# A hybrid encoder layer on eight cores: the experts' down weights are copied to bf16 in HBM ahead of the experts' stage

## The chip, the cores and the metric

The kernel runs on the 8 cores of one Trainium2 chip. All cores run the same program; two cores at a time work on the same batch element, so that each core computes a whole sequence, and no core waits for another. The metric is the device time in microseconds of the slowest core.

## The reference

```python
n = rmsnorm(h, g_mix)                                 # h: (L=4112, 1024), 16 meta tokens first
q1,q2,k1,k2,v,u = split(n @ w_in)                     # one input projection, 2048 wide
a = diff_attention(q1,q2,k1,k2,v, lam)                # 4 heads, bidirectional ALiBi
p = multiscale_pool(u) @ pool_w * pool_scale          # centred windows 2, 4, 8, 16
h = h + concat(a, p) @ w_o
# expert choice: 16 experts, each takes the 514 tokens with the largest affinity
x2 = rmsnorm(h, g_ffn);  aff = softmax(x2 @ router_w)
gate, idx = top_k(aff.T, 514);  xg = x2[idx]
hid = silu(xg @ w_gate[e]) * (xg @ w_up[e])           # (514, 2816)
h[idx] += (hid @ w_down[e]) * gate                    # (514, 1024)
return rmsnorm(h, g_final)[16:]
```

All inputs are f32. w_gate[e] and w_up[e] are 1024 x 2816, w_down[e] is 2816 x 1024: 11.5 MB each in f32, for 16 experts.

## The kernel before

Everything is written out by hand: every engine has its own instruction list, in program order, and semaphores between them. There are three blocks, with a barrier of all engines between each and the next.

**Projection.** SyncE (SP) and ScalarE (ACT) load constants, SP loads six 1 MB pieces of w_in, which DVE and ACT cast to bf16, and then the 33 token tiles of 128 rows (`xt`, 512 KB each, two buffers). Nine chunks of four tiles (the last has one) are normed, transposed and multiplied. GpSimd (POOL) only clears some buffers.

**Attention.** SP loads two pieces of w_in and four of w_o (`stgB`), then for each of nine chunks the four token tiles again, once for the norm and once for the residual, and stores the new h and the normed h (`acc0`, `acc1`, `n2d`). Between these, hundreds of steps of scores, exponentials and products run from SBUF alone, with no DMA of the kernel in them. POOL clears `QT` and then waits for the end of the stores.

**Experts.** A bisection on DVE and TensorE (PE) finds the thresholds, then come the 16 experts. An expert has 11 steps `pi`, 256 of its 2816 inner columns each. In a step PE does four units, each of 8 matmuls with gate weights and 8 with up weights (L887), and six small matmuls for the token list of the next expert (L829, L830); ACT applies silu to each unit (L1075), DVE multiplies into `hidT` (L1010). After the 11 steps PE does the down product, 220 matmuls on `Wd` and `hidT` (L906); DVE scales its result into `yt`, which POOL adds to `acc` by indirect DMAs; POOL also gathers the next expert's tokens, PE transposes them (L853) and DVE writes them to `xgT` (L957).

The weights come as f32 through a ring of four 1 MB buffers `stg`, loaded by SP in the order gate, up, down of each step (L812, L815; `n` counts the loads, 528 in all). ACT casts gate and up into `Wg` and `Wu` (three buffers each, L1044), DVE casts down into `Wd` (one buffer of 22 x 1024 columns, L1003). SP issues load `n` when the cast of load `n-4` is done. ACT's list has for each step `q` the two casts of `q` first and then the four silus of step `q-1`; a unit on PE may be at most two units ahead of its `hidT` product (`pe.wait_ge(S("hid"), u - 1)`). The first `Wd` cast of an expert waits until the down product of the expert before is done, and stands on DVE behind `yt` and `xgT`.

Of the kernel before, what the change touches and what calls it, by code (L numbers as in the profile page):

```python
# [16 lines left out]
D = 1024  # L17
# [59 lines left out]
def build(debug=False):  # L77
# [21 lines left out]
    dram = {n: din(n, s, t) for n, s, t in names}  # L99
    out = nc.dram_tensor("out", [4096, D], F32, kind="ExternalOutput").ap()  # L100
    accs = [nc.dram_tensor(f"acc{i}", [LP, 512], F32, kind="Internal").ap() for i in range(2)]
    n2d = nc.dram_tensor("n2d", [LP, D], BF16, kind="Internal").ap()

    sems = {}
# [6 lines left out]
    with ExitStack() as g:  # L111
# [30 lines left out]
        ssq = sb("ssq", [128, 1], F32, s1)  # L142
        rstd = sb("rstd", [128, 1], F32, s1)
        bank = [ps(f"bk{i}", [128, 512], F32, s1) for i in range(8)]


        with ExitStack() as sa:
# [254 lines left out]
            def pool_proj(p):  # L402
                p.memset(epsc[:], EPS).then_inc(S("epsc"), 1)
                p.memset(UT[0][:], 0.0).then_inc(S("ut0"), 1)
                p.memset(UT[1][:], 0.0).then_inc(S("ut0"), 1)
                p.wait_ge(S("poolc"), 28)
                p.memset(UT[0][:, :, 136:528], 0.0).then_inc(S("ut8"), 1)

# [22 lines left out]
        with ExitStack() as sq_:  # L431
# [296 lines left out]
            with nc.Block() as block:  # L728
                @block.tensor
                def _(e):  # L730
                    pe_attn(e)

                @block.vector
                def _(e):
                    dve_attn(e)

                @block.scalar
                def _(e):
                    act_attn(e)

                @block.gpsimd
                def _(e):
                    e.memset(QT[:], 0.0).then_inc(S("qt0"), 1)
                    for i in range(2):
                        e.wait_ge(S(f"accst{i}"), 32 * ((NT + 1 - i) // 2))
                    e.wait_ge(S("n2st"), 16 * NT)

                @block.sync
                def _(e):
                    sp_attn(e)  # L750
# [3 lines left out]
        with ExitStack() as s2:  # L754
# [34 lines left out]
            def dbank(st, half):  # L789
                return (st + 5 * half) % 7  # L790


            def casts_before(n):

                return n - n // 3, n // 3

            def sp_moe(sp):
                n = 0
                for e in range(NE):
                    wgv = w_gate[e].rearrange("(c p) n -> p c n", p=128)  # L800
                    wuv = w_up[e].rearrange("(c p) n -> p c n", p=128)
                    wdv = w_down[e].rearrange("(f p) n -> p f n", p=128)
                    for pi in range(NP):
                        for k in range(3):
                            if n >= 4:
                                a, d = casts_before(n - 3)
                                if (n - 4) % 3 == 2:
                                    sp.wait_ge(S("cast_dve"), d)
                                else:
                                    sp.wait_ge(S("cast_act"), a)  # L810
                            if k < 2:
                                sp.dma_start(out=stg[n % 4][:].rearrange("p (c n) -> p c n", c=8),  # L812
                                             in_=(wgv, wuv)[k][:, :, 256 * pi:256 * (pi + 1)]).then_inc(S(f"stg{n % 4}"), 16)
                            else:
                                sp.dma_start(out=stg[n % 4][:].rearrange("p (f n) -> p f n", f=2),  # L815
                                             in_=wdv[:, 2 * pi:2 * pi + 2, :]).then_inc(S(f"stg{n % 4}"), 16)
                            n += 1

            def pe_list(pe, e, j):

# [35 lines left out]
            def pe_moe(pe):  # L856
                for it in range(BISECT_ITERS + 1):
                    pe.wait_ge(S("cntp"), it + 1)
                    if it < BISECT_ITERS:
                        pe.matmul(B[0][:, 0:NE], lhsT=onesf[:], rhs=cntp[:], start=True, stop=True).then_inc(S("cnt"), 1)  # L860
                    else:
                        pe.matmul(B[0][:, 0:NE], lhsT=K["ltri"][:], rhs=cntp[:], start=True, stop=True).then_inc(S("cnt"), 1)
                for j in range(NT):
                    pe_list(pe, 0, j)
                pe_cv(pe, 0)
                pe_xgT(pe, 0)
                u = 0
                for e in range(NE):
                    nxt = e + 1 < NE
                    pe.wait_ge(S("xgTw"), 5 * (e + 1))  # L870
                    for pi in range(NP):
                        w = (e * NP + pi) % 3
                        for fl in range(2):
                            for half in range(2):
                                c0 = half * 257
                                bg, bu = (2 * u) % 4, (2 * u + 1) % 4
                                if u >= 2:
                                    pe.wait_ge(S("hid"), u - 1)
                                if pi == 0 and fl == 0:
                                    if e >= 1:  # L880
                                        pe.wait_ge(S("yt"), 10 * e)
                                    pe.wait_ge(S("idx"), e + 1)
                                for k, (wt, bb) in enumerate(((Wg[w], bg), (Wu[w], bu))):
                                    if fl == 0 and half == 0:
                                        pe.wait_ge(S("cast_act"), 2 * (e * NP + pi) + k + 1)
                                    for cc in range(8):
                                        t = pe.matmul(B[bb][:, 0:257], lhsT=wt[:, cc, fl * 128:(fl + 1) * 128], rhs=xgT[:, cc, c0:c0 + 257],  # L887
                                                      start=cc == 0, stop=cc == 7)
                                t.then_inc(S("gu"), 1)
                                u += 1  # L890
                        if nxt:
                            for j in range(3 * pi, 3 * pi + 3):
                                pe_list(pe, e + 1, j)
                    if nxt:
                        pe_cv(pe, e + 1)
                    pe.wait_ge(S("hid"), 44 * (e + 1))
                    pe.wait_ge(S("cast_dve"), NP * (e + 1))
                    if nxt:
                        pe.wait_ge(S("idx"), e + 2)
                        pe.wait_ge(S("cv"), 2 * (e + 1) + 2)  # L900
                    for half in range(2):
                        if half == 1:
                            pe.wait_ge(S("yt"), 10 * e + 5)
                        for f in range(NF):
                            for st, (s0, ns) in enumerate(SLOT_TILES):
                                t = pe.matmul(B[dbank(st, half)][:, :], lhsT=hidT[:, f, s0:s0 + 128], rhs=Wd[:, f, half * 512:(half + 1) * 512],  # L906
                                              start=f == 0, stop=f == NF - 1)
                        t.then_inc(S("down"), 1)
                    if nxt:
                        pe_xgT(pe, e + 1)  # L910
# [49 lines left out]
            def dve_moe(v):  # L960
# [29 lines left out]
                for e in range(NE):  # L990
# [3 lines left out]
                    for pi in range(NP):  # L994
                        q = e * NP + pi
                        if nxt:
                            for j in range(3 * pi, 3 * pi + 3):
                                dve_map(v, e + 1, j)
                        n = 3 * q + 2
                        v.wait_ge(S(f"stg{n % 4}"), 16 * (n // 4 + 1))  # L1000
                        if pi == 0 and e >= 1:
                            v.wait_ge(S("down"), 2 * e)
                        v.tensor_copy(out=Wd[:, 2 * pi:2 * pi + 2, :], in_=stg[n % 4][:].rearrange("p (f n) -> p f n", f=2)).then_inc(S("cast_dve"), 1)  # L1003
                        for fl in range(2):
                            for half in range(2):
                                v.wait_ge(S("gu"), u + 1)
# [27 lines left out]
            def act_moe(act):  # L1034
                u = 0
                for e in range(NE):
                    for pi in range(NP):
                        q = e * NP + pi
                        for k, wt in enumerate((Wg[q % 3], Wu[q % 3])):
                            n = 3 * q + k  # L1040
                            act.wait_ge(S(f"stg{n % 4}"), 16 * (n // 4 + 1))
                            if q >= 3:
                                act.wait_ge(S("gu"), 4 * (q - 2))
                            act.activation(out=wt[:, :, :], in_=stg[n % 4][:].rearrange("p (c n) -> p c n", c=8), func=AF.Copy).then_inc(S("cast_act"), 1)  # L1044
                        if q >= 1:
                            u = act_silu(act, u, q - 1)
                        if pi == 0:
                            act_cv(act, e)
# [192 lines left out]
```

## Time and profile before

| | |
|---|---|
| median of 3 runs | 5941.11 us (5921.36 to 6017.75) |
| profiled execution | 5916.3 us |
| its span, slowest of 8 cores | 5914.7 us (the others from 5843.9) |
| PE busy | 73% of the span |
| DVE, ACT busy | 42%, 40% |
| POOL busy | 6% |
| moved by DMA | 736 MB, 124 GB/s over the span |

The projection ends near 508 us, the attention near 2568 us, the experts' first gate matmul starts at 2718 us and the last down product ends at 5750 us; a final norm takes the rest. How to read it: a share of busy time is a mean over stages with different limits, so each stage has to be read by its own waits. In the views below, "idle before, releaser" is the time in which an engine stood still ahead of an instruction and what ended that. In timelines a row is a run of like instructions: start, duration, engine, line, operation, output<-input, count, and in brackets the idle time ahead.

### The profile page before, as it was taken

To read this page: it belongs to the slowest core of one execution; us is meant where nothing else is said; L and a number is where in the kernel's file an instruction comes from. 1 tells how busy PE (TensorE), PEld (TensorE's weight loads), DVE (VectorE), ACT (ScalarE), POOL (GpSimd) and SP (SyncE) were. 2 spreads that over 40 slices of the span, in tenths; PEclk is the share of its full clock that TensorE was granted. 3 is DMA by queue.
4 is the path that set the end of the run, shared out by engine and by line. 5 is a ranking of instruction groups with operands and counts; after the bars stand their busy time and mean duration, and the time that the engine had idled before them with its cause. 6 is when DMAs were issued, how large, how long until landed. Compare 5 with 4: busy or idle time off the path is not lost.

```text
span 5914.7 us, 79511 instructions; the slowest of 8 cores (5843.9 to 5914.7 us)
## 1 busy us (share of the span) xinstructions
PE 4288.8 (73%) x24302; PEld 2517.1 (43%) x24516; DVE 2501.2 (42%) x4436; ACT 2374.9 (40%) x3795; POOL 346.2 (6%) x253
## 2 busy tenths in 40 slices
PE   4654877868778687746788777878877788878770
PEld 2332333333333333334556555555556555555540
DVE  2334765747557475554223322232223323232212
ACT  2223765857557575532223322332223222332223
POOL 0000000000000000010110111001110111001110
PEclk8766987978888798767999999988898899988895
DMA  3111011010110101115667766676667666775657
GB/s 93 42 39 61 13 38 50 1 50 15 36 47 5 50 10 42 40 49 163 172 184 244 211 181 170 214 242 170 173 186 249 185 180 183 228 242 163 179 147 231
DMA packets 499159, 736.32 MB, mean 124 GB/s; under 512 B 20960, under 2 KB 394720, under 8 KB 498752
## 3 DMA queue, kind: packets, MB, share of 16 engines
q1 hardware_dynamic: 471696, 679.64, 35.1%
q0 software_dynamic: 25088, 50.55, 5.8%
q8 instruction: 215, 3.52, 0.2%
q14 instruction: 192, 1.57, 0.1%
q10 hardware_dynamic: 1968, 1.04, 0.1%
HBM read 654.73 MB, written 76.41 MB: 124 GB/s over the span
## 4 chain that ended last, share of the span: by engine, by line
PE 27%; DMA 13%; DVE 7%; issue 6%; ACT 2%; SPq 1%; DVEq 0%; ACTq 0%; POOL 0%; POOLq 0%
PE ps_B L906 13%; PE ps_B L887 12%; DMA sb_stg<-w_up 11%; DVE sb_yt L1022 1%; DMA sb_stg<-acc 1%; DVE sb_Wd L1003 1%; ACT sb_sg L1075 1%; DVE sb_Sj L935 1%; DVE sb_hidT L1010 1%; DVE sb_xgT L957 1%; DVE sb_cmpb L966 0%; SPq L812 0%; PE ps_B L853 0%; DVE sb_stg L1032 0%; PE ps_B L829 0%
## 5 line engine op out<-in xcount | busy, mean ns | idle before, releaser
L887 PE MATMUL ps_B<-sb_xgT,sb_Wg 128*128 128x257 bf16 x5632 | 842.6, 299 | 437.5 <-DVE sb_hidT L1010 406.2
L703 ACT ACTIVATE sb_PT<-sb_tmp 128x512 bf16<-128x512 f32 (+1 forms) x1606 | 947.0, 598 | 199.0 <-DVE sb_tmp L609 165.7
L1075 ACT ACTIVATE sb_sg<-ps_B 128x257 f32<-128x257 f32 x704 | 254.5, 382 | 1844.8 <-PE ps_B L887 1844.8
L609 DVE SCALAR_TENSOR_TENSOR sb_tmp<-sb_rstrip,ps_bk 128x512 f32<-128x512 f32 (+1 forms) x1342 | 816.3, 644 | 178.2 <-PE ps_bk L514 152.9
L906 PE MATMUL ps_B<-sb_Wd,sb_hidT 128*128 128x512 bf16 x3440 | 785.8, 389 | 89.6 <-DVE sb_yt L1022 59.1
L887 PEld LDWEIGHTS ps_B<-sb_xgT,sb_Wg 128*128 128x128 bf16 x5632 | 584.0, 106 | 599.8 <-issue 481.4
L887 PE MATMUL ps_B<-sb_xgT,sb_Wu 128*128 128x257 bf16 x5632 | 817.8, 293 | 0.0
L1010 DVE TENSOR_TENSOR sb_hidT<-sb_sg,ps_B 128x257 bf16<-128x257 f32 x704 | 283.9, 423 | 1250.2 <-ACT sb_sg L1075 1250.1
L523 PE MATMUL ps_bk<-sb_PT,sb_V 128*128 128x512 bf16 (+1 forms) x1573 | 591.7, 376 | 87.8 <-ACT sb_PT L703 78.4
L887 PEld LDWEIGHTS ps_B<-sb_xgT,sb_Wu 128*128 128x128 bf16 x5632 | 589.1, 105 | 116.4
L514 PE MATMUL ps_bk<-sb_QT,sb_KT 128*128 128x512 bf16 (+1 forms) x1576 | 593.7, 378 | 32.2 <-DVE sb_tmp L609 16.8
L524 PE MATMUL ps_bk<-sb_PT,sb_onesb 128*128 128x512 bf16 (+1 forms) x1532 | 578.0, 377 | 4.0 <-ACT sb_PT L703 2.3
L906 PEld LDWEIGHTS ps_B<-sb_Wd,sb_hidT 128*128 128x128 bf16 x3520 | 349.0, 100 | 522.4 <-issue 131.4
L1022 DVE TENSOR_SCALAR sb_yt<-ps_B,sb_gat 128x512 f32<-128x512 f32 (+1 forms) x160 | 107.9, 731 | 800.2 <-PE ps_B L906 800.2
L1044 ACT ACTIVATE sb_Wu<-sb_stg 128x2048 bf16<-128x2048 f32 x176 | 335.5, 1906 | 192.4 <-DMA sb_stg<-w_up 185.1
L523 PEld LDWEIGHTS ps_bk<-sb_PT,sb_V 128*128 128x128 bf16 x1606 | 158.9, 99 | 529.9 <-issue 513.0
L1044 ACT ACTIVATE sb_Wg<-sb_stg 128x2048 bf16<-128x2048 f32 x176 | 335.3, 1905 | 52.8 <-DMA sb_stg<-w_gate 47.9
L225 PE MATMUL ps_bk<-sb_identf,sb_nt 128*128 128x128 f32 x528 | 128.1, 424 | 230.5 <-DVE sb_nt L205 230.5
L1103 POOL DMA_INDIRECT acc<-sb_yt,sb_idxi x160 | 243.2, 1520 | 791.0 <-DVE sb_yt L1022 752.3
L514 PEld LDWEIGHTS ps_bk<-sb_QT,sb_KT 128*128 128x128 bf16 x1606 | 161.5, 101 | 241.0 <-issue 87.7
L935 DVE TENSOR_SCALAR sb_Sj<-sb_iota_slots,sb_pos,sb_msk 128x514 bf16<-128x514 f32 x528 | 256.5, 547 | 0.3 <-issue 0.2
L1003 DVE CAST sb_Wd<-sb_stg 128x2048 bf16<-128x2048 f32 x176 | 215.1, 1222 | 0.0
(153 smaller groups left out, 3352.6 us busy)
## 6 DMA issues: line engine op xcount, KB each, us to landing
sb_stg<-w_gate SPq DMA_DIRECT2D x176, 1024.0 KB, 7.3
sb_stg<-w_up SPq DMA_DIRECT2D x176, 1024.0 KB, 10.3
sb_stg<-w_down SPq DMA_DIRECT2D x176, 1024.0 KB, 11.1
sb_xt<-hx SPq DMA_DIRECT2D x99, 512.0 KB, 3.6
acc<-sb_stgB SPq DMA_DIRECT2D x66, 256.0 KB, 2.3
sb_stg<-acc SPq DMA_DIRECT2D x66, 256.0 KB, 3.8
out<-sb_stg SPq DMA_DIRECT2D x31, 512.0 KB, 3.0
n2d<-sb_sqj SPq DMA_DIRECT2D x33, 256.0 KB, 2.2
```

The costliest lines, as they stand in the source:

```text
L514: pe.matmul(bank[t % 3][:, 0:nq], lhsT=KT[:, mp * 2 + h // 2, kb * 128:(kb + 1) * 128], rhs=QT[:, mp * 2 + h // 2, h % 2, 0:nq], start=Tru ...
L523: pe.matmul(psO[mp][:, 0:nq], lhsT=V[:, kb, h * 128:(h + 1) * 128], rhs=PT[t % NPT][:, 0:nq], start=first, stop=last)
L524: pe.matmul(psO[2 + mp][:, 0:nq], lhsT=(onesl if kb == NT - 1 else onesb)[:, :], rhs=PT[t % NPT][:, 0:nq], start=first, stop=last).then_in ...
L609: v.scalar_tensor_tensor(out=tmp[t % NTMP][:, 0:nq], in0=strip, scalar=f, in1=bank[t % 3][:, 0:nq], op0=ALU.mult, op1=ALU.add).then_inc(S( ...
L703: act.activation(out=PT[t % NPT][:, 0:nq], in_=tmp[t % NTMP][:, 0:nq], func=AF.Exp, **kw).then_inc(S("exp"), 1)
L887: t = pe.matmul(B[bb][:, 0:257], lhsT=wt[:, cc, fl * 128:(fl + 1) * 128], rhs=xgT[:, cc, c0:c0 + 257], start=cc == 0, stop=cc == 7)
L906: t = pe.matmul(B[dbank(st, half)][:, :], lhsT=hidT[:, f, s0:s0 + 128], rhs=Wd[:, f, half * 512:(half + 1) * 512], start=f == 0, stop=f == ...
L935: v.tensor_scalar(out=Sj[j % 6][:, :], in0=K["iota_slots"][:, 0:514], scalar1=pos[:, e, j:j + 1], scalar2=msk[:, e, j:j + 1], op0=ALU.is_e ...
L1003: v.tensor_copy(out=Wd[:, 2 * pi:2 * pi + 2, :], in_=stg[n % 4][:].rearrange("p (f n) -> p f n", f=2)).then_inc(S("cast_dve"), 1)
L1010: v.tensor_tensor(out=hidT[:, 2 * pi + fl, half * 257:half * 257 + 257], in0=sg[u % 2][:, :], in1=B[(2 * u + 1) % 4][:, 0:257], op=ALU.mul ...
L1044: act.activation(out=wt[:, :, :], in_=stg[n % 4][:].rearrange("p (c n) -> p c n", c=8), func=AF.Copy).then_inc(S("cast_act"), 1)
L1075: act.activation(out=sg[u % 2][:, :], in_=B[(2 * u) % 4][:, 0:257], func=AF.Silu).then_inc(S("silu"), 1)
```

## The change

A function `pool_down`, called on POOL's queue, copies w_down to an internal bf16 array `wdb` in HBM: 176 DMAs, each of which reads a contiguous 1 MB of f32 and writes 0.5 MB of bf16, so that the DMA itself changes the type. At most six are in flight. The 22 of experts 0 and 1 are issued in the projection's block, the other 154 in the attention's. In the experts' block SP first waits for all 176; then it loads `Wd` straight from `wdb` in pieces of 0.5 MB, with no staging buffer and no cast. The ring of four `stg` now holds gate and up alone. DVE's 176 casts are gone. SP waits for the down product of the expert before at step 1, behind the gate and up loads of that step.

```diff
+        def pool_down(p, e0, e1):
+            for q in range(e0 * 11, e1 * 11):
+                if q >= 6:
+                    p.wait_ge(S(f"wdb{q % 6}"), 16 * (q // 6))
+                r = (q % 11) * 256
+                p.dma_start(out=wdb[q // 11, r:r + 256, :], in_=w_down[q // 11, r:r + 256, :]).then_inc(S(f"wdb{q % 6}"), 16)
...
                 p.memset(UT[1][:], 0.0).then_inc(S("ut0"), 1)
+                pool_down(p, 0, 2)
                 p.wait_ge(S("poolc"), 28)
...
                     e.memset(QT[:], 0.0).then_inc(S("qt0"), 1)
+                    pool_down(e, 2, NE)
...
             def sp_moe(sp):
+                for i in range(6):
+                    sp.wait_ge(S(f"wdb{i}"), 16 * ((176 + 5 - i) // 6))
...
-                        for k in range(3):
+                        for k in range(2):
                             if n >= 4:
-                                a, d = casts_before(n - 3)
-                                if (n - 4) % 3 == 2:
-                                    sp.wait_ge(S("cast_dve"), d)
-                                else:
-                                    sp.wait_ge(S("cast_act"), a)
...
+                                sp.wait_ge(S("cast_act"), n - 3)
...
+                        if pi == 1 and e >= 1:
+                            sp.wait_ge(S("down"), 2 * e)
+                        if pi >= 1:
+                            for q in ([0, 1] if pi == 1 else [pi]):
+                                sp.dma_start(out=Wd[:, 2 * q:2 * q + 2, :], in_=wdv[:, 2 * q:2 * q + 2, :]).then_inc(S(f"wd{q}"), 16)
...
-                    pe.wait_ge(S("cast_dve"), NP * (e + 1))
...
+                            if half == 0 and f % 2 == 0:
+                                pe.wait_ge(S(f"wd{f // 2}"), 16 * (e + 1))
...
-                        v.wait_ge(S(f"stg{n % 4}"), 16 * (n // 4 + 1))
-                        if pi == 0 and e >= 1:
-                            v.wait_ge(S("down"), 2 * e)
-                        v.tensor_copy(out=Wd[:, 2 * pi:2 * pi + 2, :], in_=stg[n % 4][:].rearrange("p (f n) -> p f n", f=2)).then_inc(S("cast_dve"), 1)
...
-                            n = 3 * q + k
+                            n = 2 * q + k
```

SP's queue in the middle of an expert, before: three loads a step, all into the ring (a row names engine line, operation, output<-input, shape, and the semaphores waited for).

```order
L812 DMA sb_stg<-w_gate 128x8x256 [waits s_cast_dve]
L812 DMA sb_stg<-w_up 128x8x256 [waits s_cast_act]
L815 DMA sb_stg<-w_down 128x2x1024 [waits s_cast_act]
L812 DMA sb_stg<-w_gate 128x8x256 [waits s_cast_dve]
L812 DMA sb_stg<-w_up 128x8x256 [waits s_cast_act]
L815 DMA sb_stg<-w_down 128x2x1024 [waits s_cast_act]
```

SP's queue now, from the last step of expert 0 to step 2 of expert 1.

```order
L815 DMA sb_stg2<-w_gate 128x8x256 [waits s_cast_act]
L815 DMA sb_stg3<-w_up 128x8x256 [waits s_cast_act]
L815 DMA sb_stg0<-w_gate 128x8x256 [waits s_cast_act]
L815 DMA sb_stg1<-w_up 128x8x256 [waits s_cast_act]
L822 DMA sb_Wd<-wdb 128x2x1024 [waits s_down]
L822 DMA sb_Wd<-wdb 128x2x1024
L815 DMA sb_stg2<-w_gate 128x8x256 [waits s_cast_act]
L815 DMA sb_stg3<-w_up 128x8x256 [waits s_cast_act]
L822 DMA sb_Wd<-wdb 128x2x1024
```

The ring's four buffers now cover two steps, none of its loads waits for DVE, and the loads of step 2 stand behind the wait for the down product.

POOL's queue in the projection, before.

```order
L403 MEMSET sb_epsc 128x1
L404 MEMSET sb_UT 128x2112
L405 MEMSET sb_UT 128x2112
L407 MEMSET sb_UT 128x4x392 [waits s_poolc]
L409 UNCONDITIONAL_BRANCH
```

The same place now.

```order
L413 MEMSET sb_UT 128x2112
L414 MEMSET sb_UT 128x2112
L153 DMA wdb<-w_down 16x16384 x6
L153 DMA wdb<-w_down 16x16384 [waits s_wdb0]
L153 DMA wdb<-w_down 16x16384 [waits s_wdb1]
L153 DMA wdb<-w_down 16x16384 [waits s_wdb2]
```

Copies start as soon as POOL has cleared its buffers. A copy is described as 16 runs of 16384 elements, that is 64 KB read and 32 KB written each.

## Rows read from the trace of the kernel before

**Rows 1.** The page's first part: busy time by engine

```profile
PE 4288.8 (73%) x24302; PEld 2517.1 (43%) x24516; DVE 2501.2 (42%) x4436; ACT 2374.9 (40%) x3795; POOL 346.2 (6%) x253
```

**Rows 2.** The page's slices, 148 us each: busy tenths of the DMA engines, GB/s

```profile
DMA  3111011010110101115667766676667666775657
GB/s 93 42 39 61 13 38 50 1 50 15 36 47 5 50 10 42 40 49 163 172 184 244 211 181 170 214 242 170 173 186 249 185 180 183 228 242 163 179 147 231
```

**Rows 3.** The page's costliest groups: busy us, mean ns, then idle before and releaser

```profile
L887 PE MATMUL ps_B<-sb_xgT,sb_Wg 128*128 128x257 bf16 x5632 | 842.6, 299 | 437.5 <-DVE sb_hidT L1010 406.2
...
L1044 ACT ACTIVATE sb_Wu<-sb_stg 128x2048 bf16<-128x2048 f32 x176 | 335.5, 1906 | 192.4 <-DMA sb_stg<-w_up 185.1
...
L1044 ACT ACTIVATE sb_Wg<-sb_stg 128x2048 bf16<-128x2048 f32 x176 | 335.3, 1905 | 52.8 <-DMA sb_stg<-w_gate 47.9
...
L1003 DVE CAST sb_Wd<-sb_stg 128x2048 bf16<-128x2048 f32 x176 | 215.1, 1222 | 0.0
```

**Rows 4.** Timeline of ACT: gate casts of step 2 or 1 of some experts

```profile
2728.38 1.90 ACT L1044 ACTIVATE sb_Wg<-sb_stg 128x2048 bf16<-128x2048 f32 x1
...
3225.88 1.89 ACT L1044 ACTIVATE sb_Wg<-sb_stg 128x2048 bf16<-128x2048 f32 x1
...
3303.27 1.91 ACT L1044 ACTIVATE sb_Wg<-sb_stg 128x2048 bf16<-128x2048 f32 x1 [1.22 <-DMA sb_stg<-w_gate]
...
3415.65 1.89 ACT L1044 ACTIVATE sb_Wg<-sb_stg 128x2048 bf16<-128x2048 f32 x1
...
5592.44 1.90 ACT L1044 ACTIVATE sb_Wg<-sb_stg 128x2048 bf16<-128x2048 f32 x1
```

**Rows 5.** Timeline of ACT and PE in steps 3 and 4 of expert 3

```profile
3316.35 1.90 ACT L1044 ACTIVATE sb_Wg<-sb_stg 128x2048 bf16<-128x2048 f32 x1
...
3321.01 1.04 PE L887 MATMUL ps_B<-sb_xgT,sb_Wg 128*128 128x257 bf16 x8 [0.89 <-DVE sb_hidT L1010]
...
3325.38 1.91 ACT L1044 ACTIVATE sb_Wg<-sb_stg 128x2048 bf16<-128x2048 f32 x1
...
3329.40 1.91 ACT L1044 ACTIVATE sb_Wu<-sb_stg 128x2048 bf16<-128x2048 f32 x1 [2.11 <-DMA sb_stg<-w_up]
...
3332.26 1.88 PE L887 MATMUL ps_B<-sb_xgT,sb_Wg 128*128 128x257 bf16 x8 [3.36 <-DVE sb_hidT L1010]
```

**Rows 6.** Timeline of DVE and SP where expert 3 begins

```profile
3281.76 3.37 DVE L1022 TENSOR_SCALAR sb_yt<-ps_B,sb_gat 2x512 f32<-2x512 f32 x5 [24.23 <-PE ps_B L906]
...
3295.54 0.37 SPq L812 DMA_DIRECT2D sb_stg<-w_gate  x1
```

**Rows 7.** DMA queues, 3310 to 3400 us: packets, MB, share of 16 engines

```profile
q1 hardware_dynamic: 18652, 25.00, 87.0%
```

**Rows 8.** The same, 510 to 531 us: w_o loads alone, rows of 1 KB

```profile
q1 hardware_dynamic: 5150, 5.20, 80.5%
```

**Rows 9.** The same, 130 to 480 us: loads of hx, rows of 4 KB

```profile
q1 hardware_dynamic: 3312, 12.06, 10.0%
```

**Rows 10.** The same, 3252 to 3282 us: POOL's adding DMAs alone, rows of 2 KB

```profile
q0 software_dynamic: 608, 1.05, 27.8%
```

**Rows 11.** The same, 0 to 60 us: constants, w_in, first tiles

```profile
q1 hardware_dynamic: 9448, 9.84, 57.7%
```

**Rows 12.** Waits from 0 to 130 us: total, times, longest

```profile
PE ps_bk L225 <- DVE sb_nt L205: 63.4, 8, 48.1
```

**Rows 13.** Timeline of SP where attention starts: the loads of w_o

```profile
515.97 15.54 SPq L461 DMA_DIRECT2D sb_stgB<-w_o  x4
```

**Rows 14.** Line L514: durations min/median/max ns, first and last start

```profile
L514 PE MATMUL ps_bk<-sb_QT,sb_KT x1576: 216/378/634, 566.0 to 2568.2; 128*128 128x512 bf16 x178, 128*128 128x128 bf16 x19
```

**Rows 15.** Timeline at the end of the first attention chunk, and the second's norm

```profile
739.45 0.39 SPq L476 DMA_DIRECT2D sb_xt<-hx  x1
...
746.83 1.29 DVE L620 TENSOR_TENSOR sb_stgB<-ps_bk,sb_xt 128x512 f32<-128x512 f32 x2
...
777.30 1.06 ACT L190 ACTIVATE sb_sqj<-sb_xt 128x1024 bf16<-128x1024 f32 x1 [2.72 <-DMA sb_xt<-hx]
```

More of the change, by code:

```diff
@@ L101, in build @@
     accs = [nc.dram_tensor(f"acc{i}", [LP, 512], F32, kind="Internal").ap() for i in range(2)]
+    wdb = nc.dram_tensor("wdb", [NE, FF, D], BF16, kind="Internal").ap()
     n2d = nc.dram_tensor("n2d", [LP, D], BF16, kind="Internal").ap()
@@ L790, in dbank @@
                 return (st + 5 * half) % 7
-            def casts_before(n):
-                return n - n // 3, n // 3
             def sp_moe(sp):
+                for i in range(6):
+                    sp.wait_ge(S(f"wdb{i}"), 16 * ((176 + 5 - i) // 6))
                 n = 0
@@ L801, in sp_moe @@
                     wuv = w_up[e].rearrange("(c p) n -> p c n", p=128)
-                    wdv = w_down[e].rearrange("(f p) n -> p f n", p=128)
+                    wdv = wdb[e].rearrange("(f p) n -> p f n", p=128)
                     for pi in range(NP):
-                        for k in range(3):
+                        for k in range(2):
                             if n >= 4:
-                                a, d = casts_before(n - 3)
-                                if (n - 4) % 3 == 2:
-                                    sp.wait_ge(S("cast_dve"), d)
-                                else:
-                                    sp.wait_ge(S("cast_act"), a)
[L811 to L816, printed above, removed]
-                            n += 1
+                                sp.wait_ge(S("cast_act"), n - 3)
+                            sp.dma_start(out=stg[n % 4][:].rearrange("p (c n) -> p c n", c=8),
+                                         in_=(wgv, wuv)[k][:, :, 256 * pi:256 * (pi + 1)]).then_inc(S(f"stg{n % 4}"), 16)
+                            n += 1
+                        if pi == 1 and e >= 1:
[3 more added lines that the diff above has]
+                                sp.dma_start(out=Wd[:, 2 * q:2 * q + 2, :], in_=wdv[:, 2 * q:2 * q + 2, :]).then_inc(S(f"wd{q}"), 16)
             def pe_list(pe, e, j):
@@ L998, in dve_moe @@
                                 dve_map(v, e + 1, j)
-                        n = 3 * q + 2
-                        v.wait_ge(S(f"stg{n % 4}"), 16 * (n // 4 + 1))
-                        if pi == 0 and e >= 1:
-                            v.wait_ge(S("down"), 2 * e)
-                        v.tensor_copy(out=Wd[:, 2 * pi:2 * pi + 2, :], in_=stg[n % 4][:].rearrange("p (f n) -> p f n", f=2)).then_inc(S("cast_dve"), 1)
                         for fl in range(2):
```

## The prediction

> **What bounds the kernel now.** I first read the share of busy time [rows 1]: PE is busy 73% of the span, POOL 6%, so POOL's queue is free to issue. The slices [rows 2] split the program into two unlike parts. Up to slice 18, projection and attention, the DMA engines are busy one tenth of the time. From there on, with the experts, they are busy six or seven tenths, a mean over down products with hardly any traffic and gate/up steps that are nearly full: between 3310 and 3400 us SP's queue alone takes 87% of the 16 engines at 25.00 MB in 90 us, 278 GB/s [rows 7].
>
> Who waits there? The groups say that PE stood idle 406.2 us ahead of L887 for `hidT`, and ACT 185.1 us ahead of its up casts and 47.9 us ahead of its gate casts for the weight loads, 233 us together [rows 3]. The timeline joins the two. In a step without a load wait PE stands still 0.89 us, and the step, from gate cast to gate cast, takes 3325.38 - 3316.35 = 9.03 us; in the next one the up cast waits 2.11 us for its load, the silus stand behind it on ACT, and PE waits 3.36 us [rows 5]. The 0.89 us are what is left when no load is late: two casts of 1.9 us ahead of the silus against a PE that may be only two units ahead. The slow first matmuls behind the longer wait (1.88 us for eight in place of 1.04) come on top.
>
> So in gate/up steps the loads set the pace. From step 2 of expert 0 to step 2 of expert 15 it is (5592.44 - 2728.38) / 15 = 190.9 us an expert. The one interval with the down product in it takes 3303.27 - 3225.88 = 77.4 us [rows 4]; the other ten take 113.5 us, 11.35 us each (here 3415.65 - 3303.27 = 112.4). Against 9.03 that is 2.3 us a step.
>
> **What the change gives in the experts' stage.** The cost of a row on one DMA engine: 1 KB rows 0.805 x 21 us x 16 / 5150 = 52.5 ns [rows 8]; rows of mostly 4 KB 0.100 x 350 x 16 / 3312 = 169 ns [rows 9]. A step had 128 rows of 1 KB and 16 of 4 KB on each engine: 6.7 + 2.7 = 9.4 us. It keeps the 128 and gets 16 rows of 2 KB, which nothing here shows alone; between 52.5 and 169 I take 95 ns: 6.7 + 1.5 = 8.2 us (bounds 7.6 and 9.4). That is less than PE's 9.03, where it was more: before, 9.4 us at 87% use is 10.8 us. At 87% use the new step would be 9.4 us. The ring helps too: four buffers for two loads a step let SP issue two steps ahead, and no load waits for DVE. I take 9.3 us a step: ten steps 93, a gain of 20.5 us an expert, 307 us for 15. The last expert adds some 10. **Gain 315 us**. The bounds: at 9.03 us all the way 23.2 x 15 + 15 = 363; with the 16 rows at no gain beyond their queueing, 10 us a step, 13.5 x 15 + 5 = 208.
>
> The moved wait: SP now stops at step 1 for the down product, and the gate load of step 2 is behind it and two `Wd` loads of 0.5 MB. Before, the same load waited for the `Wd` cast, which DVE reached only behind `yt` and `xgT`: issued at 3295.54, while DVE began the last `yt` at 3281.76, the end of the down product [rows 6]. It is now issued some 13 us earlier, and is cast no earlier than 3303.27: over 20 us for 1 + 1 + 1 MB. POOL's adding DMAs run at the same time (608 x 219 ns / 16, 8 us of all engines, from 0.278 x 30 x 16 / 608) [rows 10]. Nothing is lost there, and I count no gain. DVE's 176 casts of 1222 ns, 215 us [rows 3], had no idle time ahead of them and lie beside PE's matmuls: nothing. `Wd` now arrives a step at a time well ahead of the down product: nothing. SP's wait for all copies at the stage's start is covered by the bisection; if the copies end in attention's block it is zero.
>
> **What the copies cost.** One copy moves 64 KB on each engine. Priced by bytes read at the 4 KB rows' rate, 169 ns for 3.64 KB, it is 3.0 us; by the adding rows, the only ones here in which a DMA does arithmetic, 219 ns for 1.73 KB, it is 8.3 us. A copy is one read and one write, nearer to the plain row, but writes HBM as well: I take 5 us. The 154 copies of the attention then take 770 us out of 508 to 2568; at 8.3 us 1280; they fit until 13 us a copy. In the score phases they meet no traffic of the kernel. They do elsewhere:
> - Projection's start. PE first runs at 48.1 us [rows 12], and until then everything hangs on loads: 0.577 x 60 = 35 us of all engines are SP's [rows 11]. If queues share time evenly, this doubles: +35 to +50. The most is all 22 copies ahead of it, 22 x 3.0 to 8.3 = 66 to 183. I take 50.
> - Attention's start. The first score is at 566.0, 58 us behind the first load [rows 14], and SP takes until 531.5 to issue the w_o loads [rows 13]. These cost 5150 x 52.5 ns / 16 = 17 us for 5.2 MB, 21 for the 6.3, and the tiles 6. Shared evenly: +30.
> - Chunk ends. At each there are four tile loads for the norm, two at a time, on the path (ACT waits 2.72 us for one), and four residual loads with some 3.7 us to spare (issued at 739.45, about 3.7 us for its 512 KB, used at 746.83) [rows 15]. A tile load at half speed takes 3 to 4 us more: 4 x 4 and 4 x 3 make near 30 us a chunk end. Chunks are (2568.2 - 566.0) / 8.3 = 240 us apart, so copies over 770 us meet three: +90.
>
> **Loss 170 us** (bounds 80 and 600). Sum against the profiled execution: 5916.3 - 315 + 170 = 5771. The median of the runs lies 25 us above the profiled one, so I predict 5796, called **5795 us**. About 2% is what a measurement of this kernel can tell from no change; that line is at 5822.
>
> **Where a rule speaks against it.** All rows of before that share an engine are 4 KB or less, so the trace doesn't show what a run of 64 KB does to rows queued behind it. The Trainium skill (DMA: Bandwidth & Descriptors, Queues, rings and completion order) says that each DMA engine goes round-robin between its queues packet by packet, and finishes a whole packet first. By that rule a row of SP waits for a whole piece of a copy, however long that is, and not for an even share of time; its result is the first rival. The same page (SDMA does more than copy) puts the arithmetic unit's limit at 2048 elements; a copy would then go in pieces of 8 KB, an estimate of 0.4 to 1.0 us each by the rates above, and the loss would lie near 270 us.
>
> **The rivals.**
> 1. *SP's rows wait for whole pieces of copies: slower.* Place: the start of attention. An engine has 384 rows of 1 KB of w_in and w_o to bring, and 32 of 4 KB. If each 4 KB of them lets one 64 KB piece pass, 128 pieces pass before the first score, 3.0 to 8.3 us each; at 4 us 512 us, and 88 us in the projection with its 22. Loss 600, and 5941 - 315 + 600 = 6226. It decides from the point where 150 pieces cost the gain: 2.1 us a piece. For it: the runs of 64 KB in the order. Against it: that a run of 64 KB is moved without a break is an assumption, and no row here has one.
> 2. *The runs are cut, and SP's rows wait for a whole short piece each: no change.* With an eighth of a run, 0.6 us a piece: 128 x 0.6 = 75 at attention's start, all 22 copies ahead in the projection 105, chunk ends 90: loss 270, 5896.
> 3. *The weight loads stay the bound*: 10.3 us a step, gain 160, loss 170: 5950.
> 4. *The copies don't fit*: at over 13 us each they lengthen the attention, at 16 us by 154 x 3 = 460 us, and with the first two losses of 80: 6165. The adding row's 8.3 us speaks against it.
>
> **Chances.** Forecast 0.50, with its own range 5660 to 5840; rival 1 0.20; rival 2 0.17; rival 3 0.08; rival 4 0.05. The low end takes the full gain of 363 and a loss of 80: 5658. The high end reaches rival 1 at 4 us a piece: 6230; above it lie its dearer half and a copy that doesn't fit. Faster by over 2%: 0.49, the forecast's case with a small part of it lost to under 2% and a small part of rival 2 won. Within 2% (5822 to 6060): 0.27. Slower: 0.24.
>
> **What would show it.** In the profile after: ACT's waits ahead of L1044 near 30 us in place of 233; gate cast to gate cast 9.0 to 9.5 us; PE's idle ahead of L887 near 1 us a step; DMA queue 0 with 176 copies whose time gives 3.0 to 8.3 us each. PE's first matmul at 80 to 100 us in place of 48, first score near 650 in place of 566, chunk ends longer by 30 us as long as queue 0 is busy. Wrong would be: a first score beyond 800 us (rival 1), copies still running at the attention's last chunk (rival 4), load waits of over 100 us left on ACT (rival 3).

## The result, and where the time went

The changed kernel takes 6380.1 us and 6379.2 us; set against the kernel before the ratio is 1.076, 95% interval [1.068, 1.083]: slower by 7.6%. The forecast was 5795 us and a gain. Some executions of every kernel here, the profiled one of the change among them, show one die or both at a lower granted clock and take longer, so every time given is of an execution without that, and the rows of the change are from core 3, the slowest core of its undisturbed die, whose span is 6370.7 us against 5914.7 before.

The page's slices of core 3, 159 us each, answer to [rows 2]: busy tenths of PE and of the DMA engines.

```profile
PE   0664000027878778778774788888888888888880
DMA  8111999960010010110111566666666666666656
```

There are two holes in PE's line that were not there, one in the first slice and a long one from the fifth to the ninth, and in both the DMA engines are full. Line L524, the score matmul (L514 before), says how long the holes are:

```profile
L524 PE MATMUL ps_bk<-sb_QT,sb_KT x1606: 216/378/634, 1396.7 to 3395.7; 128*128 128x512 bf16 x162, 128*128 128x128 bf16 x17
```

Against [rows 14] the sum closes. The first score comes 1396.7 - 566.0 = 830.7 us later. All the scores then take 1999.0 us in place of 2002.2. From the last score to the end it is 6370.7 - 3395.7 = 2975.0 us in place of 5914.7 - 2568.2 = 3346.5: 371.5 us less. 830.7 - 3.2 - 371.5 = 456.0, the difference of the spans. The 371.5 us are on the high side, as core 2, whose rows stand for the kernel before, is the slowest of its cores in this stretch: core by core, 0 to 3, it became 317.7, 332.2, 382.3 and 333.3 us shorter, 341 in the mean. So the change does in the experts' stage somewhat more than was forecast, and loses more than twice that ahead of the first score.

**The experts' stage.** The groups of core 3 that answer to [rows 3]:

```profile
L892 PE MATMUL ps_B<-sb_xgT,sb_Wg 128*128 128x257 bf16 x5632 | 763.0, 280 | 179.4 <-DVE sb_hidT L1011 147.9
L1045 ACT ACTIVATE sb_Wg<-sb_stg 128x2048 bf16<-128x2048 f32 x176 | 334.7, 1902 | 0.1
L1045 ACT ACTIVATE sb_Wu<-sb_stg 128x2048 bf16<-128x2048 f32 x176 | 334.4, 1900 | 0.0
```

ACT's 233 us of waits for loads are gone, all of them, and PE's wait for `hidT` fell from 406.2 to 147.9 us, 0.89 us a step: the two casts ahead of the silus, as the prediction read it. The matmuls became shorter too, the gate ones from 299 to 280 ns each: before, the first ones behind a long wait were slow, and the mean granted clock of TensorE in this stage is 0.94 now (3545 to 6206 us) and was 0.91 (2718 to 5750 us). The timeline of ACT, gate casts of step 2 of expert 0, of steps 1, 2, 3 and 4 of expert 3, and of step 2 of expert 15:

```profile
3562.82 1.90 ACT L1045 ACTIVATE sb_Wg<-sb_stg 128x2048 bf16<-128x2048 f32 x1
...
3986.15 1.89 ACT L1045 ACTIVATE sb_Wg<-sb_stg 128x2048 bf16<-128x2048 f32 x1
4064.35 1.90 ACT L1045 ACTIVATE sb_Wg<-sb_stg 128x2048 bf16<-128x2048 f32 x1
4073.13 1.90 ACT L1045 ACTIVATE sb_Wg<-sb_stg 128x2048 bf16<-128x2048 f32 x1
4081.91 1.90 ACT L1045 ACTIVATE sb_Wg<-sb_stg 128x2048 bf16<-128x2048 f32 x1
...
6071.52 1.90 ACT L1045 ACTIVATE sb_Wg<-sb_stg 128x2048 bf16<-128x2048 f32 x1
```

A step takes 8.78 us, and nearly every step does; only the first of an expert takes 9.7. The interval with the down product in it takes 78.2 us (77.4 before). An expert takes (6071.52 - 3562.82) / 15 = 167.2 us in place of 190.9.

**The holes.** The timeline of PE on core 3: the first transposes of projection and of attention, with the idle time ahead of each, and the first scores.

```profile
154.41 1.94 PE L234 MATMUL ps_bk<-sb_identf,sb_nt 128*128 128x128 f32 x8 [154.41 <-DVE sb_nt L214]
...
1367.98 1.94 PE L234 MATMUL ps_bk<-sb_identf,sb_nt 128*128 128x128 f32 x8 [756.68 <-DVE sb_nt L214]
...
1396.73 0.81 PE L524 MATMUL ps_bk<-sb_QT,sb_KT 128*128 128x512 bf16 x3 [1.73 <-ACT sb_QT L671]
```

The first came at 48.1 us before [rows 12], so the projection loses 106 us. What the DMA queues do there, between 10 and 90 us (packets, MB written, share of 16 engines):

```profile
q0 software_dynamic: 524, 8.72, 97.1%
q10 hardware_dynamic: 579, 0.18, 1.7%
q1 hardware_dynamic: 563, 0.05, 0.7%
```

q0 holds the copies, q1 is SP's queue, q10 ACT's. In 80 us the two loaders get some 570 packets each, and as these are the short rows of constants, only 0.05 and 0.18 MB. The attention's loads begin at 612.0 us and its scores 785 us later; it was 58 us. ACT shows what it waits for there:

```profile
1039.97 1.91 ACT L660 ACTIVATE sb_wo<-sb_stgB 128x2048 bf16<-128x2048 f32 x1 [313.43 <-DMA sb_stgB<-w_o]
1353.61 1.91 ACT L660 ACTIVATE sb_wo<-sb_stgB 128x2048 bf16<-128x2048 f32 x1 [311.73 <-DMA sb_stgB<-w_o]
```

ACT casts every second load, so 313 us are two loads of 1 MB. The DMA queues between 700 and 1000 us show why:

```profile
q0 software_dynamic: 1980, 32.44, 96.5%
q1 hardware_dynamic: 1980, 2.00, 3.6%
```

1980 packets of the copies, 1980 rows of SP. The two queues alternate, one for one, and a packet of a copy is 32.44 MB / 1980 = 16.4 KB written, so 32.8 KB read, and takes 0.965 x 300 x 16 / 1980 = 2.34 us. A row of SP is 1 KB and 87 ns (0.036 x 300 x 16 / 1980). A 1 MB load has 64 such rows on each engine: 64 x 2.43 = 155 us, 311 for two. The Trainium skill (DMA: Bandwidth & Descriptors, Queues, rings and completion order) says that an engine goes round-robin between its queues and finishes a packet before it turns; the trace agrees, with 1980 against 1980. The same section has some 9 to 17 descriptors as typical for a packet; here SP's turn is a single row, and the measurement decides.

POOL issued the attention's copies from 615.5 to 1345.1 us, one each 4.8 us. The last cast of w_o is at 1353.6 us: the loads and the copies ended within some 20 us of each other.

### The profile page after: what moved, and what is told of

It is laid out like the page before. It is cut to its first block and busy times, and to the rows that moved or that the text cites. A ratio compares the mean times of both kernels' runs of the same rounds, so it can differ in the third digit from the quotient of the medians.

```text
span 6639.0 us, 79709 instructions; the slowest of 8 cores (6332.2 to 6639.0 us)
## 1 busy us (share of the span) xinstructions
PE 4575.9 (69%) x24516; PEld 2618.1 (39%) x24516; DVE 2319.5 (35%) x4260; ACT 2369.4 (36%) x3795; POOL 432.2 (7%) x429
## 3 DMA queue, kind: packets, MB, share of 16 engines
q14 instruction: 190, 1.56, 0.1%
## 5 line engine op out<-in xcount | busy, mean ns | idle before, releaser
L912 PE MATMUL ps_B<-sb_Wd,sb_hidT 128*128 128x512 bf16 x3520 | 948.1, 442 | 83.3 <-DVE sb_yt L1023 59.1
L1076 ACT ACTIVATE sb_sg<-ps_B 128x257 f32<-128x257 f32 x704 | 268.9, 385 | 1950.9 <-PE ps_B L892 1948.8
L892 PE MATMUL ps_B<-sb_xgT,sb_Wg 128*128 128x257 bf16 x5632 | 862.9, 305 | 72.5 <-DVE sb_hidT L1011 35.5
L892 PE MATMUL ps_B<-sb_xgT,sb_Wu 128*128 128x257 bf16 x5632 | 861.6, 305 | 0.0
L533 PE MATMUL ps_bk<-sb_PT,sb_V 128*128 128x512 bf16 (+1 forms) x1606 | 617.6, 385 | 79.8 <-ACT sb_PT L713 72.8
L892 PEld LDWEIGHTS ps_B<-sb_xgT,sb_Wu 128*128 128x128 bf16 x5632 | 610.0, 108 | 130.9
L524 PE MATMUL ps_bk<-sb_QT,sb_KT 128*128 128x512 bf16 (+1 forms) x1606 | 619.6, 388 | 29.6 <-DVE sb_tmp L619 16.0
L912 PEld LDWEIGHTS ps_B<-sb_Wd,sb_hidT 128*128 128x128 bf16 x3520 | 384.8, 110 | 641.7 <-issue 589.8
L534 PE MATMUL ps_bk<-sb_PT,sb_onesb 128*128 128x512 bf16 (+1 forms) x1560 | 602.2, 386 | 0.0
L234 PEld LDWEIGHTS ps_bk<-sb_identf,sb_nt 128*128 128x128 f32 x528 | 102.8, 222 | 1089.9 <-issue 1089.9
L524 PEld LDWEIGHTS ps_bk<-sb_QT,sb_KT 128*128 128x128 bf16 x1606 | 164.1, 102 | 247.5 <-issue 124.7
```

What stands on the lines that cost most here:

```text
L524: pe.matmul(bank[t % 3][:, 0:nq], lhsT=KT[:, mp * 2 + h // 2, kb * 128:(kb + 1) * 128], rhs=QT[:, mp * 2 + h // 2, h % 2, 0:nq], start=Tru ...
L533: pe.matmul(psO[mp][:, 0:nq], lhsT=V[:, kb, h * 128:(h + 1) * 128], rhs=PT[t % NPT][:, 0:nq], start=first, stop=last)
L534: pe.matmul(psO[2 + mp][:, 0:nq], lhsT=(onesl if kb == NT - 1 else onesb)[:, :], rhs=PT[t % NPT][:, 0:nq], start=first, stop=last).then_in ...
L1076: act.activation(out=sg[u % 2][:, :], in_=B[(2 * u) % 4][:, 0:257], func=AF.Silu).then_inc(S("silu"), 1)
```

## The experiments

First, the gain without the cost.

**11 copies in place of 176.**

```diff
-                pool_down(p, 0, 2)
...
-                    pool_down(e, 2, NE)
+                    e.wait_ge(S("qt"), 8)
+                    pool_down(e, 0, 1)
...
-                    wdv = wdb[e].rearrange("(f p) n -> p f n", p=128)
+                    wdv = wdb[0].rearrange("(f p) n -> p f n", p=128)
```

> Only the 11 copies of expert 0 are made, behind the first chunk's queries in the attention, and every expert loads its down weights from there (so experts 1 to 15 use the wrong ones); the experts' stage is otherwise that of the change. It separates what the new stage gives from what the copies cost. Both theories expect the same: the 24 us an expert seen in the change's trace (167.3 in place of 190.9), 375 us in all, so about 5540 us. If the new stage's calm steps came in some way from the late start instead, it would be nearer to 5900.

Measured: 5552.8 us (the profiled run 5574.7), first score at 557.6 us, last at 2563.7. From the last score to the end a core takes 2986.9 us in the mean of all eight, where it took 3312.9 before. So the new experts' stage is worth some 326 us a core with no late start. The change itself has 341 on cores 0 to 3; what the other 15 us are is open.

**The copies behind the first loads.** One line in POOL's list, ahead of the 154 copies:

```diff
+                    e.wait_ge(S("qt"), 8)
                     pool_down(e, 2, NE)
```

> The change, but the attention's 154 copies begin when the first chunk's queries are ready, behind the loads of w_in, w_o and the first tiles. Theory A, row by row: on each DMA engine one row of SP's queue alternates with one piece of a copy of 2.34 us. The first score comes at about 670 us (612 + 58), the scores of a chunk hide 33 copies, and at the first chunk's end each tile's 32 rows (stores of h and of the normed h, tile load) cost 32 x 2.4 = 78 us: some 315 us more for that end, then the copies are nearly done. Total 5540 + 104 (projection) + 345 = 5990 us. Theory B, the copies go first: SP's transfers stand until all copies are over; 121 copies are left at the first chunk's end, 580 us: 6225 us.

Measured: 6071.0, 6065.2 and 6071.5 us; ratio to before 1.021 [1.018, 1.023]. First score at 668.1 us, last at 3083.3: the hole has moved to the end of the first chunk. The timeline of SP there, the tile loads of one tile and of the next, and the DMA queues from 830 to 920 us:

```profile
829.29 0.41 SPq L486 DMA_DIRECT2D sb_xt<-hx  x1
...
928.32 0.74 SPq L486 DMA_DIRECT2D sb_xt<-hx  x1
```

```profile
q0 software_dynamic: 559, 9.14, 92.7%
q1 hardware_dynamic: 558, 1.28, 5.1%
```

99 us a tile in place of 10, at 559 packets against 558 rows. Theory A was 81 us low (78 us a tile expected), theory B 154 us high. A start behind the loads isn't enough: whatever SP needs later pays.

**Shorter packets.** The bf16 array's rows are padded, so that a copy goes as 256 rows:

```diff
-    wdb = nc.dram_tensor("wdb", [NE, FF, D], BF16, kind="Internal").ap()
+    wdb = nc.dram_tensor("wdb", [NE, FF, D + 64], BF16, kind="Internal").ap()
...
-                p.dma_start(out=wdb[q // 11, r:r + 256, :], in_=w_down[q // 11, r:r + 256, :]).then_inc(S(f"wdb{q % 6}"), 16)
+                p.dma_start(out=wdb[q // 11, r:r + 256, 0:D], in_=w_down[q // 11, r:r + 256, :]).then_inc(S(f"wdb{q % 6}"), 16)
...
```

> The change, but rows of the bf16 array are padded by 64 elements, so that a copy can't be merged into 16 long runs and goes as 256 rows of 4 KB read and 2 KB written, an eighth of the piece in the change's trace; amount, order and start of the copies stay. Theory A, row by row: a piece costs about 0.3 to 0.35 us, 64 rows of a weight load 25 us in place of 155, the six loads at attention's start about 150 us in place of 740; projection's start still waits for nearly all 22 copies (100 us). Total near 5815 us. Theory B, the copies' amount of traffic is what SP waits for: as the change, 6380 us.

Measured: 5885.6 us, a single execution. First score at 761.3 us, last at 2899.8. The queues between 640 and 740 us:

```profile
q0 software_dynamic: 4655, 8.97, 77.9%
q1 hardware_dynamic: 4112, 5.58, 23.4%
```

A packet now takes 0.779 x 100 x 16 / 4655 = 268 ns, and SP moves 5.58 MB in 100 us where it moved 2.00 in 300. The turns are only nearly even here, 4655 to 4112. The time is 71 us above theory A's 5815 and 495 us below theory B. The copied bytes are the same; what changed is the length of a packet and the pitch of the rows written, which lie 128 bytes further apart.

**Longer rows of SP.** The other side of the same rule: w_o in rows of 4 KB.

```diff
-                    sp.dma_start(out=stgB[i % 2][:].rearrange("p (c n) -> p c n", c=8), in_=src)...
+                        sp.dma_start(out=stgB[i % 2][:].rearrange("p (c n) -> p c n", c=2), in_=w_o_v[:, 2 * i - 4:2 * i - 2, :])...
```

> The change, with another shape of SP's own loads: the four loads of w_o take two blocks of 128 full rows (4 KB) in place of eight blocks of a quarter row (1 KB); same bytes, same copies, same order. An engine then has 128 rows of 1 KB and 64 of 4 KB for the six loads, 192 in place of 384. Theory A, one row of SP to one piece of a copy: 192 x 2.45 = 470 us for the six loads, the first score near 1190 us in place of 1397, the 34 copies that are left mostly beside the first scores: 6170 us. Theory C, SP gets a fixed share of bytes or of time beside the copies: same bytes, so as the change, 6370 us.

Measured: 6188.1 and 6223.3 us; first score at 1021.8 us in the former. The queues between 800 and 900 us:

```profile
q0 software_dynamic: 619, 10.13, 89.1%
q1 hardware_dynamic: 620, 2.36, 11.0%
```

One for one again, 619 and 620, and more MB in 100 us (2.36) than SP had in 300 with short rows (2.00). DVE casts two loads of w_o 87.3 us apart (777.55 and 864.84), 43.7 us for each 1 MB with 16 rows an engine, against 157. A row four times as long waits no longer; what is paid is the number of rows. The first score was expected at 1190, which charged the first w_in load in full; here as in the change it passed freely, cast 10 us after its issue, before the copies had filled the queue, and that is 64 rows, some 157 us, less. The total came out 18 us above the expected since the copies left over met the first chunk's end, where tiles again follow each other at 97 us.

**One copy in flight.**

```diff
-                if q >= 6:
-                    p.wait_ge(S(f"wdb{q % 6}"), 16 * (q // 6))
+                if q >= 1:
+                    p.wait_ge(S(f"wdb{(q - 1) % 6}"), 16 * ((q - 1) // 6 + 1))
```

> The change with one copy in flight in place of six: POOL waits for the landing of each copy before it issues the next. Theory A: while a copy's issue and landing leave the engines without a piece (some 3 us of a period of 7.7), SP's rows pass at 52 ns each, so that a 64-row load takes about 10 us in place of 155; projection and attention start with +30 us each, chunk ends cost some 30 us more for five of them: 5750 us. Theory B, SP's transfers wait until the copies are over: 154 x 7.7 us ahead of the first score, over 6600 us.

Measured: 5622.9 and 5629.3 us, first score at 598.9 us, last at 2635.6. POOL issues a copy each 5.9 us, hardly less often than each 4.8 us, and in the gaps SP's rows pass. DMA queue between 700 and 750 us, in which SP had nothing in flight:

```profile
q0 software_dynamic: 272, 4.72, 53.2%
```

The same packet takes 0.532 x 50 x 16 / 272 = 1.56 us, where it took 2.34 with six in flight. The expectation of 5750 had kept 2.34 us, and was too high by 127 us.

**What a packet's 2.34 us are.**

> What sets the time of a piece. The 176 copies are f32 to f32 (1 MB read, 1 MB written), issued as in the change, with no change of type; 11 copies with the change of type come behind them for expert 0, from which all experts load their down weights (those of experts 1 to 15 are so the wrong ones). If the change of type sets the 2.34 us of a piece (4.8 us a copy), a plain copy goes at the rate of plain rows, 3.0 to 3.5 us: near 6100 us in all. If bytes read and written do (1.5 MB in 4.8 us), a plain copy takes 6.4 us: near 6600 us.

The edit is a second copy function, f32 to an f32 array, in place of the first for all 176 copies; only the 11 of expert 0 are made again with the change of type, for the experts' stage. Measured: 6671.9 us, a single execution, first score at 1681.9 us. Queues between 700 and 1000 us:

```profile
q0 software_dynamic: 1493, 48.96, 96.4%
q1 hardware_dynamic: 1492, 1.50, 3.3%
```

A packet of 32.8 KB read and 32.8 KB written takes 3.10 us, one with the change of type, 32.8 and 16.4 KB, 2.34 us: 21.2 and 21.0 GB/s, read and written together. The change of type costs nothing here that shows beside the bytes. On all 16 engines that is some 340 GB/s a core, on 8 cores at once. The Trainium skill (DMA: Bandwidth & Descriptors, Specifications) gives HBM's limit for a core as about 358 GB/s; a limit of that size would fit both rates. A lone copy with its 1.56 us goes at 16 x 31 = some 500 GB/s while it lasts, above that figure, so it would have to be a limit over a longer time or over several cores. No run here had one core copying alone: what sets the 2.34 us stays open.

**Paced copies.** No copy in the projection, 22 at the start of each chunk's scores:

```diff
-                pool_down(p, 0, 2)
...
-                    pool_down(e, 2, NE)
+                    for c in range(8):
+                        e.wait_ge(S("qt"), 8 * (c + 1))
+                        pool_down(e, 2 * c, 2 * c + 2)
```

> The change, but no copy in the projection, and in the attention 22 copies are issued at the start of each of the first eight chunks' scores, where SP has nothing in flight: 22 x 4.8 = 106 us within a chunk's scores of over 150 us. Theory A and theory B both expect the copies to meet no transfer of SP: 5540 to 5570 us. If the copies cost something by themselves (HBM, POOL, the engines' own instruction loads), it shows here as the distance to the kernel with 11 copies: up to 100 us.

Measured: 5565.9, 5568.6 and 5589.5 us, ratio to before 0.938 [0.935, 0.942]: faster by 6.2%. Line L522, the score matmul, and the timeline of POOL at the first chunk's first and last copy and the second's first:

```profile
L522 PE MATMUL ps_bk<-sb_QT,sb_KT x1606: 215/378/635, 567.2 to 2566.2; 128*128 128x512 bf16 x162, 128*128 128x128 bf16 x17
```

```profile
567.73 3.21 POOL L152 DMA_DIRECT2D wdb<-w_down  x6 [58.11 <-ACT sb_QT L669]
...
650.29 0.49 POOL L152 DMA_DIRECT2D wdb<-w_down  x1 [4.52 <-DMA wdb<-w_down]
799.51 0.49 POOL L152 DMA_DIRECT2D wdb<-w_down  x1 [148.73 <-ACT sb_QT L669]
```

All 176 copies, with their full packets and six in flight, cost nothing that these runs can tell: first and last score stand where they stood before (566.0 and 2568.2), and the kernel with 11 copies, at 5552.8 and 5574.7, is within the spread. In a chunk's scores SP has no transfer, and nobody is there to be delayed.

**Bytes or ring.** The gain in the experts' stage has two possible sources, fewer bytes a step and a ring of four that gate and up have for themselves. On the paced kernel:

```diff
+                        m = e * NP + pi
+                        if m >= 2:
+                            sp.wait_ge(S(f"dmy{m % 2}"), 16 * (m // 2))
+                        sp.dma_start(out=dmy[m % 2][:], in_=wdv[:, 2 * pi:2 * pi + 2, :]).then_inc(S(f"dmy{m % 2}"), 16)
```

> Whether the experts' gain is from fewer bytes or from the ring. On the kernel with paced copies, SP loads in each step 0.5 MB more of the bf16 array into a buffer that nobody reads, so that a step again moves 3 MB, but gate and up still have the ring of four for themselves. Theory D, bytes: 3 MB a step cost 11.3 us as before the change: 165 steps x 2.5 us more than 5566, 5980 us. Theory E, the ring: before, 3 MB took 9.4 to 9.8 us of the engines, and the rest of a step was loads issued late; with loads two steps ahead a step takes what the engines need, 9.8 us: 5566 + 165 x 1.0 = 5730 us, and ACT's waits for loads stay small.

Measured: 5778.2, 5778.7 and 5785.4 us; ratio to before 0.976 [0.972, 0.980]. ACT's waits and SP's queue from 3300 to 3390 us, the last 14 us of which already belong to the down product:

```profile
L1050 ACT ACTIVATE sb_Wu<-sb_stg 128x2048 bf16<-128x2048 f32 x176 | 335.3, 1905 | 156.5 <-DMA sb_stg<-w_up 142.3
```

```profile
q1 hardware_dynamic: 18941, 22.59, 83.1%
```

A packet takes 0.831 x 90 x 16 / 18941 = 63.2 ns, a step's 160 of them on an engine 10.1 us. Before, it was 67.2 ns (0.870 x 90 x 16 / 18652, [rows 7]) and 144 packets, 9.7 us, while a step took 11.35. The gate casts of step 2 of expert 0 and of expert 15:

```profile
2727.77 1.90 ACT L1050 ACTIVATE sb_Wg<-sb_stg 128x2048 bf16<-128x2048 f32 x1
...
5462.17 1.90 ACT L1050 ACTIVATE sb_Wg<-sb_stg 128x2048 bf16<-128x2048 f32 x1
```

An expert takes 182.3 us, and a step outside the interval of 77.3 us with the down product (182.3 - 77.3) / 10 = 10.5 in the mean: not far above what the engines need, where before 1.7 us lay between the two. The total is 48 us above theory E's 5730 and 202 below theory D. So both sources count. From the last score to the end a core takes, in the mean of all eight, 3312.9 us before, 3200.5 here and 2982.6 with the paced copies: 112 us come with the ring (and with DVE's casts gone), 218 with the bytes. By the times of whole runs, 5919, 5778 and 5567 us, the ring's part is two fifths in place of a third. As the engines here have a little more to do than before, the ring's part is, if anything, larger. Load waits on ACT of 142.3 us are not small, as theory E wanted them: a step near the engines' rate has them.

## Why the prediction was wrong

**What bounds the kernel, and the experts' stage: the mechanism right, the step too long.** Gain forecast 315 us, measured 341 in the mean of cores 0 to 3 (371.5 against the slowest core before). The step was taken at 9.3 us, it is 8.78. The floor of 9.03, from gate cast to gate cast, was no floor: in the same step before, PE's own first gate matmuls are 8.78 us apart, and it was the gate cast that came late.

```profile
3316.43 1.04 PE L887 MATMUL ps_B<-sb_xgT,sb_Wg 128*128 128x257 bf16 x8
...
3325.21 1.04 PE L887 MATMUL ps_B<-sb_xgT,sb_Wg 128*128 128x257 bf16 x8
```

And the ring was given no weight of its own, though it is a third or more of the gain. The engines' need was forecast at 8.2 us a step; with 63.2 ns over 160 rows, and 52.5 ns for the 128 of 1 KB, a 2 KB row costs 106 ns, and the step 8.4 us.

**The time of a copy: right, with some luck.** 5 us taken, 4.8 measured. It was a pick between 3.0 and 8.3 us; the run with f32 copies showed afterwards that the bytes read and written together account for it. The copies fit into the attention, and the wait at the experts' start is free.

**The step that failed: how two queues share an engine.** "If queues share time evenly", with no row behind it, was the assumption behind +50, +30 and +90. Measured are +106 in the projection, +727 at attention's start and nothing at chunk ends, since no copy was left by then. An even share of time would have doubled 27 us of loads; an even share of turns, with turns of 87 ns against 2340 ns, multiplies them by 28, until the copies run out: 154 x 4.8 = 739 us, and 22 x 4.8 = 106 us. The loss ahead of the first score is 831 us where 80 were forecast; that alone turns the gain into a loss.

**Rival 1 was the right mechanism**, at 0.20, and its sign, a first score beyond 800 us, was there with 1396.7. Its price was low: it let 4 KB of SP's rows pass for each piece. The turn is a single row, whatever its length, and so 384 + 32 rows are enough to meet all 308 packets of an engine. Its other guess was high, a packet being half of a 64 KB run. Forecast for it 6226, measured 6380, beyond the range's 6230. The point from which it decides, 2.1 us a piece, was passed: 2.34 us a packet, and two packets a run of 64 KB. The row that spoke for it, runs of 16384 elements in POOL's queue, was in view; so was the rule that the prediction cites from the Trainium skill. I let the even share have half the chance without a row that showed it.

**Rivals 2 to 4 didn't occur**: no short packets, no load waits left on ACT, and the copies fit. The prediction's estimate from the Trainium skill (DMA: Bandwidth & Descriptors, SDMA does more than copy), that a copy would go in pieces of 2048 elements, differs from the trace: a packet writes 16.4 KB, 8192 elements. The measurement decides.

## What to carry to other kernels

A background copy is priced by the length of its packets against the number of rows of the transfers it runs beside, not by its bytes or its share of an engine: in these runs a row waited for one whole packet each time, so ask at every moment in which such a copy is in flight who loads something, and in how many rows. Then put it where nobody does, which here made 831 us of loss into nothing with the few lines of the paced kernel; if there is no such place, keep one in flight (5622.9 us), cut its packets (5885.6), or give the loads longer rows (6188.1). And a staging ring should belong to the transfers that set the pace: giving the third stream a path of its own was worth half as much as its bytes or more.

## What the runs showed of the hardware

- Two queues on the 16 engines took turns one for one: 1980 and 1980, 559 and 558, 619 and 620, 1493 and 1492 packets, with packets of 1 to 4 KB on one side and 16 to 33 KB written on the other; with packets of 2 KB written on POOL's side it was 4655 and 4112. Three queues did so too: 524, 579 and 563.
- A run of 64 KB from HBM to HBM went as two packets of 32.8 KB read, with or without a change of type, at 21 GB/s of reads and writes together on each engine with six copies in flight, and 31 GB/s (49.2 KB in 1.56 us) with one.
- A DMA that changes f32 to bf16 moved its bytes, read and written, at the rate of one that does not: 21.0 and 21.2 GB/s on each engine.
